# Delta-rule layer: inverse levels half a unit later, beta and gate rows turned behind the third projection, a weight tile split ahead of the decays

### Which function is being tuned?

```python
def gdn_mixer(h, w_in, conv_w, a_log, dt_bias, norm_w, w_out):
    B, S, _ = h.shape
    proj = h @ w_in                                   # 1024 -> 3072 + 1024 + 16
    qkv = jax.nn.silu(causal_dwconv(proj[..., :DN_CONV_DIM], conv_w))
    z = proj[..., DN_CONV_DIM:DN_CONV_DIM + DN_V].reshape(B, S, DN_HEADS, DN_DV)
    beta_raw = proj[..., DN_CONV_DIM + DN_V:DN_CONV_DIM + DN_V + DN_HEADS]
    alpha_raw = proj[..., DN_CONV_DIM + DN_V + DN_HEADS:]
    ...                                               # q, k normed per head, v
    beta = jax.nn.sigmoid(beta_raw)
    g = -jnp.exp(a_log) * jax.nn.softplus(alpha_raw + dt_bias)
    o = chunk_gated_delta(q, k, v, g, beta)
    o = rms_norm(o, norm_w) * jax.nn.silu(z)
    return o.reshape(B, S, DN_V) @ w_out

def chunk_gated_delta(q, k, v, g, beta):
    ...
    g = jnp.cumsum(g, axis=-1)
    decay = ...                                       # exp(g_i - g_j), lower triangle
    A = jnp.where(strict, jnp.einsum('bnhik,bnhjk->bnhij', kb, k) * decay, 0.0)
    T = A + jnp.eye(C, dtype=jnp.float32)
    sol = lax.linalg.triangular_solve(T, rhs, left_side=True, lower=True, unit_diagonal=True)
    ...                                               # a scan over the chunks
```

### What was edited?

On TensorE, the transposes of the beta and gate rows (`turn_ab`) move from behind the second product to behind the third, and the first unit's k rows and the cumulative sum of the gates move from behind the third to behind the fourth. In the v and z units `level_first(u)` moves from behind the unit's first product to behind its second, and `level_second(u)` from there to behind the first product of the next unit; ScalarE's and VectorE's copies for them move accordingly. On GpSimd one weight tile is split ahead of the first decays. On SyncE the inverses and the grams are loaded for one unit ahead instead of two (for the first unit only one set of inverses is loaded instead of three), and the finished inverses are stored a unit later.

```diff
@@ SyncE, k and q units @@
+                if u == UNITS - 1:
+                    load_inverses(0)
                 if u:
                     keep_k(u - 1)
                 keep(KQ, u, kq[u % 2][:, 0, :], s_silu[0], u + 1, st_k)
                 if u % 2:
                     w.load_to(sp, tile0 + u + 5)
-                if u == UNITS - 1:
-                    for ahead in range(LB):
-                        load_inverses(ahead)
                 if u:
                     keep_a(u - 1)
@@ SyncE, v and z units @@
                     keep_a(UNITS - 1)
-                    load_grams(1)
-                    load_grams(2)
...
-                if u:
-                    sp.wait_ge(s_y64, u)
-                    sp.dma_start(plane(YT, u - 1), yt[(u - 1) % LB][:, :, :]).then_inc(st_y[(u - 1) % LB], 16)
+                if u > 1:
+                    sp.wait_ge(s_y64, u - 1)
+                    sp.dma_start(plane(YT, u - 2), yt[(u - 2) % LB][:, :, :]).then_inc(st_y[(u - 2) % LB], 16)
                 if u == 5:
                     store_diag(1)
-                if u and u + 2 < UNITS:
-                    load_inverses(u + 2)
-                    load_grams(u + 2)
+                if u + 1 < UNITS:
+                    load_inverses(u + 1)
+                    load_grams(u + 1)
...
-            sp.wait_ge(s_y64, UNITS)
-            sp.dma_start(plane(YT, last), yt[last % LB][:, :, :]).then_inc(st_y[last % LB], 16)
+            for u in (last - 1, last):
+                sp.wait_ge(s_y64, u + 1)
+                sp.dma_start(plane(YT, u), yt[u % LB][:, :, :]).then_inc(st_y[u % LB], 16)
@@ GpSimd, k and q units @@
             for u in range(UNITS):
+                if u == 1:
+                    w.subtract_to(pool, tile0 + u + 3)
                 if u:
                     decayed(u - 1)
                 if u % 2:
@@ TensorE, k and q units @@
                 project(2 * u, u // 2 * 2)
-                if u:
+                if u == 1:
+                    turn_ab(0)
+                    turn_ab(1)
+                elif u:
                     k_rows(u - 1)
-                if u == 1:
-                    pe.wait_ge(s_gd, GD_STEP)
-                    nc.tensor.matmul(bank[6][:, 0:64], upper[:, :], small[:, 5, :], start=True, stop=True)
-                    nc.tensor.matmul(bank[6][:, 64:128], core.ones[:, :], small[:, 5, :], start=True, stop=True)\
-                        .then_inc(s_gp, 1)
                 project(2 * u + 1, u // 2 * 2 + 1)
                 if u == 0:
                     pe.wait_ge(core.ab_split, half + 1)
                     project_ab(0)
                     project_ab(1)
-                    turn_ab(0)
-                    turn_ab(1)
                 if u == 1:
+                    k_rows(0)
+                    pe.wait_ge(s_gd, GD_STEP)
+                    nc.tensor.matmul(bank[6][:, 0:64], upper[:, :], small[:, 5, :], start=True, stop=True)
+                    nc.tensor.matmul(bank[6][:, 64:128], core.ones[:, :], small[:, 5, :], start=True, stop=True)\
+                        .then_inc(s_gp, 1)
                     pe.wait_ge(s_gd, GD_COPIED)
                     pe.wait_ge(s_ga, GA_EGL)
                     nc.tensor.transpose(bank[6][0:64, 2 * P:3 * P], gc, core.ident[:, :]).then_inc(s_gp, 1)
@@ TensorE, v and z units @@
                 if u == 0:
                     k_rows(UNITS - 1)
-                level_first(u)
-                if u:
+                else:
+                    level_second(u - 1)
                     v_rows(u - 1)
                 project(32 + 2 * u + 1, UNITS + u // 2 * 2 + 1)
                 if u == 0:
                     gram(UNITS - 1)
-                level_second(u)
+                level_first(u)
+            v_rows(UNITS - 1)
+            level_second(UNITS - 1)
             level_first(UNITS)
-            v_rows(UNITS - 1)
             level_second(UNITS)
@@ ScalarE, v and z units @@
-                copy_level(u)
                 if u:
                     v_rows(u - 1)
                 tanh(2, u)
...
                 ACTE.activation(zs[u % 2], bank[(m + 1) % 3][:, :], ACT.Tanh, scale=0.5).then_inc(s_tanh[3], 1)
+                copy_level(u)
...
+            v_rows(UNITS - 1)
             copy_level(UNITS)
-            v_rows(UNITS - 1)
@@ VectorE, v and z units @@
-                level(u)
+                if u:
+                    level(u - 1)
                 silu(2, u, conv[i][:, :])
...
+            level(UNITS - 1)
             level(UNITS)
```

### What did one profiled run look like?

How to read it: one execution, slowest core, us unless ns; L and a number is a source line. 1 busy time by engine, 2 the same in 40 slices (tenths; PEclk the granted TensorE clock), 3 DMA queues, 4 the chain that set the end, 5 groups by cost and what they waited for, 6 DMA issues and landing times.

```text
span 3657.7 us, 49158 instructions
## 1 busy us (share of the span) xinstructions
PE 3341.0 (91%) x18887; PEld 2698.0 (74%) x18887; DVE 2362.9 (65%) x3858; ACT 1463.7 (40%) x2541; POOL 1018.6 (28%) x517
## 2 busy tenths in 40 slices
PE   4997889799889999999969998998999999989997
PEld 3676668688777777788757776876878777778876
DVE  6997868974456764455567766797646554455564
ACT  3664355433344124222336654653334431332232
POOL 1123333311133124122411242432111421422242
PEclk7998899899999999999979999998999999999999
DMA  4334445454653522111231122655448221221112
GB/s 166 99 106 124 144 117 144 129 132 130 242 174 91 167 87 87 42 36 36 69 121 48 51 59 64 165 133 129 134 115 332 76 57 47 64 71 36 36 52 87
DMA packets 569014, 383.82 MB, mean 105 GB/s; under 512 B 67802, under 2 KB 522445, under 8 KB 568781
## 3 DMA queue, kind: packets, MB, share of 16 engines
q1 hardware_dynamic: 568781, 380.68, 35.2%
HBM read 299.01 MB, written 80.54 MB: 104 GB/s over the span
## 4 chain that ended last, share of the span: by engine, by line
PE 74%; DVE 16%; issue 3%; ACT 3%; DMA 2%; SPq 1%; POOL 1%; ACTq 0%; DVEq 0%; POOLq 0%
PE bank L229 58%; DVE dnp_conv L1731 2%; DVE h_lo L680 2%; DVE res_ada_sums L278 2%; DVE res_h L668 1%; PE bank L2220 1%; DVE res_sq_total L704 1%; DVE dnp_diag_term L1809 1%; PE bank L2451 1%; DVE dnp_diag_inv L1812 1%; PE bank L2009 1%; PE bank L1423 1%; PE bank L2465 1%; PE bank L2439 1%; PE bank L2000 1%
## 5 line engine op out<-in xcount | busy, mean ns | idle before, releaser
L229 PE MATMUL bank<-h_hi,w_hi 128*128 128x512 f32 x3616 | 1479.9, 409 | 68.9 <-POOL w_lo L211 18.0
L229 PE MATMUL bank<-h_lo,w_hi 128*128 128x512 f32 x3616 | 1428.6, 395 | 0.0
L229 PE MATMUL bank<-h_hi,w_lo 128*128 128x512 f32 x3616 | 1427.8, 395 | 0.0
L211 POOL TENSOR_TENSOR w_lo<-w_raw,w_hi 128x1024 fp32r<-128x1024 f32 x292 | 727.1, 2492 | 1778.5 <-ACT w_hi L203 1778.5
L229 PEld LDWEIGHTS bank<-h_hi,w_hi 128*128 128x128 f32 x3616 | 692.6, 192 | 248.7 <-issue 68.3
L229 PEld LDWEIGHTS bank<-h_lo,w_hi 128*128 128x128 f32 x3616 | 693.3, 192 | 149.6 <-issue 13.2
L229 PEld LDWEIGHTS bank<-h_hi,w_lo 128*128 128x128 f32 x3616 | 691.1, 191 | 150.4
L1731 DVE SCALAR_TENSOR_TENSOR dnp_conv<-dnp_raw,dn_conv_w,dnp_conv 128x512 f32<-128x512 f32 x288 | 256.0, 889 | 138.8 <-ACT dnp_conv L1553 131.1
L203 ACT ACTIVATE w_hi<-w_raw 128x1024 fp32r<-128x1024 f32 x292 | 305.8, 1047 | 83.5 <-DMA w_raw<-in_pool_w_in 26.1
L720 DVE SCALAR_TENSOR_TENSOR x_res<-bank,mod_gate,x_res 128x512 f32<-128x512 f32 x128 | 96.0, 750 | 271.8 <-PE bank L229 270.6
L779 ACT ACTIVATE res_sq<-x_res 128x512 f32<-128x512 f32 x160 | 101.0, 632 | 369.8 <-DVE x_res L720 323.8
(11 more groups left out here) (310 smaller groups left out, 4439.2 us busy)
## 6 DMA issues: line engine op xcount, KB each, us to landing
dnr_in<-dn_planes SPq DMA_DIRECT2D x112, 512.0 KB, 7.6
dn_planes<-y SPq DMA_DIRECT2D x192, 256.0 KB, 2.9
w_raw<-in_dn_w_in SPq DMA_DIRECT2D x64, 512.0 KB, 4.6
w_raw<-in_swa_w_in SPq DMA_DIRECT2D x36, 512.0 KB, 3.8
w_raw<-in_rg_w_in SPq DMA_DIRECT2D x32, 512.0 KB, 4.3
w_raw<-in_rg_w_out SPq DMA_DIRECT2D x32, 512.0 KB, 4.5
w_raw<-in_dn_w_out SPq DMA_DIRECT2D x32, 512.0 KB, 4.1
w_raw<-in_pool_w_in SPq DMA_DIRECT2D x32, 512.0 KB, 4.4
```

Source lines behind the costliest of these rows:

```text
L211: self.nc.gpsimd.tensor_tensor(self.lo[j % SLOTS][:, :, :], self.raw[j % 2][:, :, :], self.hi[j % SLOTS][:, :, :].bitcast(F32), ALU.subtra ...
L229: ins = self.nc.tensor.matmul(out, w[slot][:, k, :], x[:, k, cols], start=(k == 0 and n == 0), stop=(k == KT - 1 and n == 2))
```

### How fast was the old version?

| what | value |
|---|---|
| median of three runs | 3656.14 us |
| the profiled execution: time, span | 3659.43 us, 3657.7 us |
| TensorE matmuls busy | 3341.0 us (91%) |
| VectorE, ScalarE, GpSimd busy | 65%, 40%, 28% |
| chain that ended last: TensorE, VectorE | 74%, 16% |
| projection matmuls (L229), one | 395 to 409 ns |
| 460 to 475 us: TensorE busy, granted clock | 8.66 of 15 us, 0.82 |
| 720 to 740 us: TensorE busy, granted clock | 8.31 of 20 us, 0.66 |
| 740 to 800 us: TensorE busy, granted clock | 60.00 of 60 us, 1.00 |

### What was predicted before the run?

TensorE was taken to bound the delta layer's projection phase, running almost without a gap. Per half 3.5 + 8 + 14.5 - 3 - 2 = 21 us, about 41 us for both, hence 3615 us, range 3600 to 3638.

### Did it help?

About level: a run takes 0.23% less time than it did.

The changed kernel takes 3647.11 us, the median of 20 runs (3642.38 to 3654.11), against 3655.59 us for the kernel before, also of 20 runs. The ratio is 0.9977, with a 95% interval of 0.9970 to 0.9984: 8.5 us faster, where 41 us were forecast. The profiled execution took 3645.84 us, its span is 3644.0 us.

A forecast was written before the change was run, and what follows sets the result against it.

The forecast's parts named there:

- Turning the gate rows a projection later: Delta layer's projection phase: TensorE's 6.3 to 7.3 us wait for VectorE's copies shrinks to about 1 us; net 2 to 4.5 us per half.
- a new wait of about 3 us for the decay sums: TensorE, before the transpose then at 488.7 us: gate arithmetic, convolution and decay sums have one projection less to hide in.
- Splitting a weight tile ahead of the decays: GpSimd: the split is ready early, saving TensorE's 6 us wait plus up to 2.7 us of slow clock per half.
- The first level's wait for its matrix: TensorE, first inverse level: the 12.1 us wait goes entirely, with some 2.5 us of slow clock; 14.5 us per half.
- The later levels cost 3 us at the end of the phase: The last level pair runs behind the last projection, leaving about 3 us per half exposed.
- 2 us of small waits for loads issued one unit ahead: Inverse loads one unit ahead instead of two keep about 1 to 2 us of slack; 2 us per half allowed.
- The strongest way to a slower kernel: Loads one unit ahead come late, 1.5 us in each of 30 units, giving about 3670 us; slower had chance 0.02.

### Why was the prediction wrong?

The forecast was 3615 us; the kernel took 3647.11 us, 8.5 us faster than before instead of 41. The main cause: in units 1 to 4 of the v and z units VectorE's program has a part of the block inversion (of the 32x32 diagonal blocks) ahead of its copies of a level, and TensorE's reader of these copies now comes with half a unit less to spare. TensorE waits 14.1 us per half for them (28.3 us in eight waits) and loses about 6 us more per half in matmuls at the lower clock behind these waits. With the copies put ahead of that part and nothing else changed the kernel took 3622.29 us, with both inversion parts behind all else in the unit 3614.09 us.

Point by point, per half, measured on the first half's timelines. A product is a group of 24 projection matmuls; its number counts from 0 in the phase, 32 is the first of the v and z units, two to a unit, and the lead is how much earlier than before it starts:

- *Turning the gate rows a projection later nets 2 to 4.5 us, with a new wait of about 3 us for the decay sums.* Right: 3.5 us, and the new wait measured 3.1 us.
- *Splitting a weight tile ahead of the decays is worth 6 us and some slow clock, 8 in all.* Right: 7.8 us (3.5 us ahead before it, 11.3 behind it). With these first two points alone changed the kernel took 3633.96 us, 24 us faster than before.
- *The first level's wait for its matrix goes entirely, 14.5 us.* Right: the lead went from 13.4 to 27.6 us, by 14.2.
- *The later levels cost 3 us at the end of the phase and 2 us of small waits for loads issued one unit ahead.* This is the step that failed: what the later levels cost. The end cost 0.5 us and the later units, where the late loads are, 2.4 us. But units 1 to 4 cost 20.1 us (27.6 us ahead at product 34, 7.5 at product 44), for which the sum had no term: it left out VectorE's inversion part ahead of the copies. With the later levels alone the kernel took 3667.28 us, slower than before, though they gain 14.5 us at the first wait.
- *The strongest way to a slower kernel: loads one unit ahead come late in every unit.* Not what happened: they cost 0.7 us three times in the first half. With the copies ahead of the first inversion part, one load was late by 3.0 us, and that was for VectorE again: its product for the z gate stood behind that part, the store of z waited for it, and the loads are issued behind that store.

The lead also grew by 2.1 us in the last k and q units, from 11.3 to 13.4, for which the sum had no term either. Why is not fully shown: TensorE's waits there were longer in all (11.3 us against 8.7), but the granted clock behind the two long ones was higher, 0.76 and 0.72 over 7 us, against 0.50 over 6.7 us before. So the forecast's 3.5 + 8 + 14.5 - 3 - 2 = 21 us per half became 3.5 + 7.8 + 2.1 + 14.2 - 20.1 - 2.4 - 0.5 = 4.6. (Twice 21 is 42, where the forecast said 41.) That the kernel with both inversion parts last lands at 3614.09 us, next to the forecast, is in part luck, as the end cost less than forecast and the 2.1 us were not foreseen.

The missing term does not show if one follows the data alone (matmul, copy, matmul): between the matmuls that make a level and those that read it there is one projection before and after. It shows in the programs. VectorE's copies moved a whole unit later, their reader on TensorE half a unit. In the kernel before, VectorE was busy 50.93 of 60 us from 740 to 800 us and TensorE never waited in that stretch, so the inversion looked free. But in units 1 to 4 the copies, behind the inversion part, ended only 1.1, 3.8, 0.4 and 2.9 us before the matmuls that read them: it was free by that slack, and half a unit is some 7 us.

In unit 1 the first inversion part also waits 6.4 us for the load of its blocks, an idle stretch in which the copies, ready to run, could not. In the kernel before it waited 0.4 us. TensorE now comes to this unit 27.6 us earlier, while the load is issued 21.2 us earlier on the same count (24.3 us in the timelines, of which 3.1 us lie before the phase).

It was not too much work: with the same inversion in the same units, only later in each, TensorE waited 0.6 us for VectorE's copies in these units. Nor was it mainly the late load of the blocks: with the inversion moved to units 2 to 5, that wait of 7.6 us was gone, but 9.8 us of waits were left, and the kernel took 3641.22 us.

### What carries over to other kernels?

When a step is moved later on one engine, find its consumers' and producers' places in every other engine's program, and ask what stands ahead of them there: an engine works in order, and what was hidden by slack comes out with the slack. On an engine that serves another, put the short copies that someone waits for first, and long work that nobody waits for soon last, above all work that itself waits for a load. When a change has two separate parts, time them apart: here one was worth 24 us and the other cost about 10.

### What did the runs show of the hardware?

The granted clock was part of the loss behind three of the four waits of the first half's units 1 to 4. Behind TensorE's idle 7.58 us it was 0.55 (731.5 to 737 us), behind 1.45 us 0.66 (749 to 754), behind 4.03 us 0.57 (768.3 to 775), and behind 1.05 us it stayed at 1.00 (785 to 791). After the idle 7.58 us TensorE's matmuls of 128x512 began 0.43 us apart, against 0.23 us else: those are the levels of 1.2 and 2.4 GHz. The product behind it took 7.3 us instead of 5.7. The Trainium skill, "TensorE: Matmul & The Clock Gate", Part 1, gives 426.7 ns between such matmuls at the lower level, and the trace agrees; for the upper it gives 215.7 ns, where the trace has about 227, and for this kernel the trace decides.

VectorE's small operations stretch beside GpSimd's split of a weight tile. This is VectorE's timeline in unit 3 of the kernel after, and GpSimd's:

```profile
763.05 2.47 DVE L1811 TENSOR_TENSOR dnp_diag_term<-dnp_diag_in,dnp_diag_inv 128x252 f32<-128x252 f32 x1
765.56 0.42 DVE L1814 TENSOR_TENSOR dnp_diag_inv<-dnp_diag_inv,dnp_diag_term 128x252 f32<-128x252 f32 x1
766.01 0.42 DVE L1811 TENSOR_TENSOR dnp_diag_term<-dnp_diag_in,dnp_diag_inv 128x247 f32<-128x247 f32 x1
```

```profile
762.60 2.64 POOL L211 TENSOR_TENSOR w_lo<-w_raw,w_hi 128x1024 fp32r<-128x1024 f32 x1 [24.78 <-ACT w_hi L203]
```

An operation of 0.42 us that meets the subtraction takes 2.47 us and ends just behind it. With the level copies put ahead of the first inversion part another one took 2.50 us beside a subtraction of 2.54 us. All twelve operations of the inversion that began during such a subtraction in the kernel after took over 1 us, and so did all sixteen in the kernel before. The one of 2.47 us stood ahead of the copies that TensorE waited 4.0 us for, and about 2 us of that wait are this stretch. The Trainium skill, "SBUF — State Buffer", section "SBUF: two separate sides", says that a VectorE operation with two SBUF inputs and a GpSimd operation that reads SBUF share a port pair as an exclusive lock, and that the one that comes second blocks entirely; the trace agrees in these places. No run here took the overlap away, so its share of the loss is read from the rows, not tested.
